# Low parts of the normed input made on GpSimd, and two-bank units 6 to 20 of the up projection where 8 to 18 were

**Profile.** The page is one execution under the profiler, slowest core; times in us unless marked ns, Lnnn a source line. Parts: engine busy times, 40 slices in busy tenths (PEclk is TensorE's granted clock), DMA queues, the critical chain, the costliest instruction groups (busy, mean ns, idle before and its releaser), DMA issues.

```text
span 2056.7 us, 35431 instructions
## 1 busy us (share of the span) xinstructions
PE 2043.4 (99%) x14722; PEld 1925.8 (94%) x14722; DVE 1704.2 (83%) x2507; ACT 1104.8 (54%) x1428; POOL 289.1 (14%) x197
## 2 busy tenths in 40 slices
PE   9999999999999999999999999999999999999998
PEld 9999999899999989979989999899988999989897
DVE  8988899888789988898996669777798996758875
ACT  6887366457756635355455445535346445445542
POOL 0212055000004500001201001510000300000430
PEclk9999999999999999999999999999999999999999
DMA  7563555554235465544555444555554554535543
GB/s 267 196 194 142 185 182 185 186 208 144 103 145 183 160 212 198 184 163 148 202 185 185 164 145 184 180 169 208 184 175 150 185 186 183 185 127 182 186 166 119
DMA packets 58287, 361.74 MB, mean 176 GB/s; under 512 B 6736, under 2 KB 9360, under 8 KB 21136
## 3 DMA queue, kind: packets, MB, share of 16 engines
q1 hardware_dynamic: 58128, 359.48, 49.5%
HBM read 358.37 MB, written 1.08 MB: 175 GB/s over the span
## 4 chain that ended last, share of the span: by engine, by line
PE 87%; DVE 7%; issue 2%; ACT 2%; POOL 1%; DMA 0%; SPq 0%; DVEq 0%; ACTq 0%; POOLq 0%
PE acc L651 47%; PE acc L675 11%; PE acc L658 8%; PE acc L650 7%; PE acc L665 4%; DVE w_lo L1226 2%; ACT w_hi L2217 1%; DVE arena L1720 1%; PE acc L795 1%; PE acc L796 1%; PE acc L797 1%; DVE arena L1466 1%; PE acc L1001 1%; DVE arena L1717 1%; PE pA L1050 1%
## 5 line engine op out<-in xcount | busy, mean ns | idle before, releaser
L651 PE MATMUL acc<-in_both,w_hi 128*128 128x256 f32 x6000 | 1092.9, 285 | 1.8 <-issue 0.7
L651 PE MATMUL acc<-in_both,w_lo 128*128 128x256 f32 x3952 | 947.0, 283 | 0.1
L651 PEld LDWEIGHTS acc<-in_both,w_hi 128*128 128x128 f32 x6000 | 936.9, 192 | 6.8 <-issue 3.3
L1226 DVE TENSOR_TENSOR w_lo<-raw,w_hi 128x2048 fp32r<-128x2048 f32 (+1 forms) x349 | 757.0, 2171 | 127.7 <-ACT w_hi L2217 127.1
L2217 ACT CAST w_hi<-raw 128x2048 fp32r<-128x2048 f32 (+1 forms) x349 | 630.4, 1808 | 229.7 <-PE acc L651 143.8
L651 PEld LDWEIGHTS acc<-in_both,w_lo 128*128 128x128 f32 x3952 | 695.5, 192 | 4.5 <-DVE w_lo L1612 0.3
L2934 POOL TENSOR_TENSOR in_both<-arena,in_both 128x256 fp32r<-128x256 f32 (+1 forms) x112 | 159.4, 1423 | 1145.1 <-ACT in_both L2786 509.1
L675 PE MATMUL acc<-in_both,w_hi 128*128 128x512 f32 x952 | 227.9, 391 | 0.0
L675 PEld LDWEIGHTS acc<-in_both,w_hi 128*128 128x128 f32 x952 | 175.4, 188 | 34.2
L1998 DVE SCALAR_TENSOR_TENSOR arena<-arena,cols 128x256 f32<-128x256 f32 x480 | 200.7, 493 | 0.0
L658 PE MATMUL acc<-in_both,w_hi 128*128 128x512 f32 x704 | 168.9, 391 | 2.2 <-DVE arena L1720 1.4
(11 more groups left out here) (314 smaller groups left out, 1831.0 us busy)
## 6 DMA issues: line engine op xcount, KB each, us to landing
raw<-in_wide SPq DMA_DIRECT2D x285, 1024.0 KB, 4.8
raw<-in_narrow SPq DMA_DIRECT2D x64, 704.0 KB, 4.0
arena<-cs_rows SPq DMA_DIRECT2D x16, 256.0 KB, 4.7
arena<-in_mem SPq DMA_DIRECT2D x3, 1024.0 KB, 6.9
x<-in_x SPq DMA_DIRECT2D x4, 256.0 KB, 6.6
raw<-in_wide SPq DMA_DIRECT2D x2, 512.0 KB, 5.8
tables<-in_tables SPq DMA_DIRECT2D x1, 1024.0 KB, 17.2
arena<-cs_rows SPq DMA_DIRECT2D x16, 64.0 KB, 5.4
```

The lines of the kernel that those rows point to most:

```text
L651: return mm(outs[m], w[:, k, at], moving[:, c, :], start=start, stop=stop)
L1226: tt(w_lo[g % RAW][:, 0:n], raw[g % RAW][:, 0:n], w_hi[g % HI][:, 0:n], ALU.subtract).then_inc(lo_ready, 1)
```

**Starting point.**

| | before |
|---|---|
| time, median of 3 runs | 2057.96 us (2057.04 to 2058.07) |
| span of the profiled execution | 2056.7 us, its own time being 2058.53 us |
| TensorE busy | 2043.4 us (99%) |
| VectorE busy | 1704.2 us (83%) |
| ScalarE busy | 1104.8 us (54%) |
| GpSimd busy | 289.1 us (14%) |
| chain that ended last | TensorE 87%, VectorE 7%, issue 2%, ScalarE 2%, GpSimd 1% |

**Task.**

```python
def _rms_norm(x, w, eps=RMS_EPS):
    xf = x.astype(jnp.float32)
    y = xf * lax.rsqrt(jnp.mean(xf * xf, axis=-1, keepdims=True) + eps)
    return (y * w.astype(jnp.float32)).astype(x.dtype)
...
def _conv_ffn(h, w_up, conv_w, w_down):             # first stack, 2 layers
    u = _causal_depthwise_conv(h @ w_up.astype(h.dtype), conv_w)
    gate, val = u[..., :FFN_DIM], u[..., FFN_DIM:]   # FFN_DIM = 2816
    return (jax.nn.silu(gate) * val) @ w_down.astype(h.dtype)
...
def conv_ffn(h, w_up, ffn_dw_w, ffn_dw_b, w_down):   # second stack, 2 layers
    val, gate = jnp.split(h @ w_up, 2, axis=-1)
    gate = causal_dwconv(gate, ffn_dw_w, ffn_dw_b)
    return (jax.nn.silu(gate) * val) @ w_down
```

**Modification.** The four low-part subtractions of each of seven norms (two up projections of each stack, attention, two mixers) leave VectorE's `norm` for a new GpSimd function at the head of those stages; the first norm of the kernel, that of Mamba, keeps its own on VectorE. The bounds of the two-bank units go from 8 and 19 to 6 and 21, which makes four more units of 22 two-bank ones in each of four up projections, with one ordinary unit left after them; the order of the weight casts ahead of them is cut to match, and the down projection waits for one more freed unit before it starts.

```diff
@@ -65,7 +65,7 @@
 
 
 EARLY = 3
-TWO_FROM, TWO_TO = 8, 19
+TWO_FROM, TWO_TO = 6, 21
 WARM = 20, 8, 2, 5
 
 
@@ -460,7 +460,7 @@
 
             return name == "down" and j < units - 2 or name == "ssm_out" and 2 <= j < units - 1 or name == "ret_out"
 
-        casts_ahead = {0: 4, 1: 5, 2: 6, 4: 7, 5: 8, 7: 9}
+        casts_ahead = {0: 4, 1: 5, 2: 6, 4: 7}
 
         def two_banks(seg, u):
 
@@ -801,7 +801,7 @@
             def project(name, second_half=None, after=None, needs=None, **early):
                 seg, body, _ = units(name, second_half, after, needs, **early)
                 if seg.kind == "pair":
-                    pe.wait_ge(acc_free, seg.base - 2)
+                    pe.wait_ge(acc_free, seg.base - 1)
                 E.sweep(seg, body)
                 return seg
 
@@ -1478,15 +1478,14 @@
 
             def norm(name, nth, chunk0=0):
 
-                seg, half = take.next(), NORM_PIECES // 2
+                seg = take.next()
                 split(2, seg, 2)
                 reciprocal_std(rstd[:])
                 scaled(name, x, rstd, xn, val_ready)
                 scale_unit(seg, nth, 0)
-                low_parts(xn, chunk0, half, DC // NORM_PIECES)
                 scale_unit(seg, nth, 1)
                 split(3, seg, 3)
-                low_parts(xn, chunk0, NORM_PIECES, DC // NORM_PIECES, first=half)
+                E.passed(inh_ready, NORM_PIECES)
 
 
             def conv4(u):
@@ -2556,8 +2555,8 @@
                         act.wait_ge(acc_free, seg.base + u + 1)
                         fn(f_v[:, u % 2, :], f_a[:, u % 2, 1], ACT.Copy, scale=wcol(conv, u * FFN_TAPS + (FC * FFN_TAPS + 2))).then_inc(tap_f, 1)
 
-                    done = (0, 1, 2, 3, 4, 5, 7)
-                    for n in range(6):
+                    done = (0, 1, 2, 3, 5)
+                    for n in range(4):
                         split(n + 4, seg, n + 4)
                         for u in range(done[n], done[n + 1]):
                             silu(u)
@@ -2609,10 +2608,10 @@
                         for m in range(2):
                             copy(f_b[:, u % 2, m, :], two_banks(seg, u)[m][:, T:2 * T]).then_inc(side_b, 1)
 
-                    done = (0, 1, 2, 4, 5, 7)
-                    for n in range(6):
+                    done = (0, 1, 2, 4, 5)
+                    for n in range(4):
                         split(n + 4, seg, n + 4)
-                        for u in range(done[n], done[n + 1] if n < 5 else done[n]):
+                        for u in range(done[n], done[n + 1]):
                             used(u)
                     silu(TWO_FROM - 1)
                     split(TWO_FROM + 2, seg, TWO_FROM + 2)
@@ -2934,6 +2933,14 @@
                     tt(in_lo[:, d, :], src(u, j), in_hi[:, d, :], ALU.subtract).then_inc(gin_ready, 1)
                 E.sweep(seg, body)
 
+            def norm_low_parts(first_piece, chunk0):
+
+                each = DC // NORM_PIECES
+                for n in range(NORM_PIECES):
+                    pool.wait_ge(inh_ready, first_piece + n + 1)
+                    d = slots(chunk0 + n * each, each)
+                    tt(in_lo[:, d, :], xn[:, n * each:(n + 1) * each, :], in_hi[:, d, :], ALU.subtract).then_inc(in_ready, 1)
+
             def ffn(name, n):
                 def multiply(u, j):
 
@@ -2958,6 +2965,7 @@
                 def run():
                     nonlocal seg
                     seg = take.next()
+                    norm_low_parts(piece["norm"][n + 1 if name == "up_a" else 2 * n], 0)
                     low_parts(name, piece["hid"][n], lambda u: bass.ds(u + DC, 1), lambda u, j: f_h[:, j % 2].unsqueeze(1),
                               multiply if name == "up_a" else multiply_sum)
                     skip("down")
@@ -2966,6 +2974,7 @@
 
             def mixer(l):
                 def run():
+                    norm_low_parts(piece["norm"][3 + 2 * l], MIXER_AT)
                     skip("glu", "ret_q", "ret_k", "ret_v")
                     low_parts("ret_g", piece["ret"][l], lambda u: bass.ds(u * 2 + RET_AT, 2), lambda u, j: ret_y[:, bass.ds(u * 2, 2), :])
                     skip("gates", "ret_out", "mem_k")
@@ -2989,7 +2998,11 @@
                     tt(in_lo[:, d, :], xbc[:, 2 * g:2 * g + 2, :], in_hi[:, d, :], ALU.subtract).then_inc(gin_ready, 1)
                 skip("xbc", "z", "ssm_out")
 
-            stages(mamba, ffn("up_a", 0), lambda: skip("att_k", "att_v", "att_q", "att_o"),
+            def attention():
+                norm_low_parts(piece["norms"][0], DC)
+                skip("att_k", "att_v", "att_q", "att_o")
+
+            stages(mamba, ffn("up_a", 0), attention,
                    ffn("up_a", 1), second=lambda l: (mixer(l), lambda: skip("mem_q", "mem_v", "mem_o"),
                                                      ffn("up_b", 2 + l)))
```

**Effect.** New time over old: 1.013, so slower.

| | before | after |
|---|---|---|
| time, median | 2058.02 us (4 runs) | 2084.71 us (2083.25 to 2085.79, 4 runs) |
| ratio to before | | 1.013, 95% interval 1.0118 to 1.0143 |
| span of the profiled execution | 2056.7 us | 2083.7 us |
| TensorE busy | 2043.4 us | 2048.6 us |
| VectorE busy | 1704.2 us | 1725.1 us |

What follows compares the result with a forecast made beforehand. TensorE, busy 99% of the span, was taken as the bound: 2058.0 - 3.0 (pace) + 1.4 (GpSimd's pieces) + 0.4 (unit 6) + 0.4 (down projections) = 2057.2 us. Range 2054.0 to 2061.5 us; no change within 0.2% had 0.77.

Steps and rivals of the forecast that it cites:

- The pace of two-bank units, 3.0 us gained: TensorE, four up projections: sixteen more two-bank units at 5.57 us instead of 5.76 us each save 3.0 us.
- GpSimd's pieces: Seven norms: pieces take about 1.4 us, more beside a split; TensorE waits 0.2 us a norm, 1.4 us in all.
- The waits ahead of the first two-bank unit: Up projections: today 1.4 us in two waits for VectorE's taps; at unit 6, 0.1 us more in each of four.
- The 2.6 us of VectorE's time returned at each norm: Seven norms: VectorE loses four low parts of about 0.65 us each, letting it run ahead towards unit 6.
- The down projection, 0.1 us in each of four: Second unit of each down projection: unit 21's taps come some 0.7 us later, 0.1 us of wait each, 0.4 in all.
- The strongest way to the other side, 2066 us: GpSimd's last piece 1 us late at seven norms, unit 6 waits 1 us more four times; slower by more: 0.15.

**Why the prediction was wrong.**

The forecast was 2057.2 us, no change, from 3.0 us gained and 2.2 us of new waits. Measured were 2084.7 us, against 2058.0 us before.

- **The pace of two-bank units, 3.0 us gained: right.** With the low parts on GpSimd and one input of VectorE's scaling read from PSUM, so that the two do not collide, TensorE was busy 2044.3 us with 15 two-bank units in each up projection and 2042.4 us with 11. The first had the half clock for three stretches of 3.4 us, worth 5.1 us; without them the difference is 3.2 us for the larger number.
- **GpSimd's pieces, "0 to 0.5 us of wait, say 0.2 at each of seven norms": wrong, and the main cause of the loss.** The prediction read in a row that a GpSimd product stands still while a VectorE weight split runs (the row ends that split at 262.58 us, not 262.50, which leaves GpSimd 0.60 us behind it), and asked only when GpSimd would be done. It did not ask the reverse: what a GpSimd instruction does to VectorE. GpSimd's pieces took 1.3 to 1.6 us each and were done at 251.92, well ahead. But three of the four kept VectorE's scaling, which reads two operands from SBUF, standing for about a microsecond each: the eight instructions took 6.37 us instead of 3.26, the fourth piece met the split of unit 3 (3.06 us instead of 2.29), everything behind them on VectorE slipped, and the low weights of unit 3 landed at 254.07 us instead of 251.65. TensorE waited 12.0 us at the seven fourth units. With the low parts moved alone the kernel took 2071.5 us; with the same move but one input of the scaling in PSUM it took 2055.2 us. So the collision, and not the move, cost 16.3 us there; in the whole change the same three lines give 15.2 us back (2084.7 to 2069.5). The Trainium skill has the rule in "SBUF — State Buffer", section "Who interferes with whom": a VectorE instruction with two SBUF inputs contends with a GpSimd instruction that reads SBUF, one with at most one SBUF input (outside the two-port modes) does not, and the port pair that the two share is an exclusive lock. By that rule the moved pieces had to be weighed against the scaling, and the traces agree on both counts: the longest scaling instruction was 1526 ns in the kernel after where the median is 480, and 483 ns at most with that input in PSUM.
- **The waits ahead of the first two-bank unit, today's and "0.1 us more in each of four": wrong by 7.5 us.** The waits went from 2.2 to 10.1 us. A two-bank unit needs the bank of the unit two before it, an ordinary one that of four before, so unit 6 asks for unit 4's bank, while VectorE is still catching up from the norm. It does so slowly: in the second stack its weight splits follow one another every 4.9 us (1264.76 to 1269.67 in the kernel after) against TensorE's 5.76 us a unit, since each stands in a chain of ScalarE's cast, VectorE's split and the product. Two units earlier means two such gains fewer, and the split of unit 7 stands ahead of unit 4's product. With the bounds alone changed the kernel took 2074.9 us and these waits were 14.2 us; with the product put ahead of that split in the second stack it took 2071.2 us and they were 10.4 us. The prediction had the trace for this: TensorE already waited ahead of unit 8, so there was no slack to spend.
- **The 2.6 us of VectorE's time returned at each norm: it never came.** 2.6 us of low parts left VectorE, and 3.1 us of standing still in the scaling came in their place. In the first up projection VectorE came to the taps of unit 0 9.0 us behind the start of the scaling before, and 10.5 us after. With the low parts moved and the scaling's input in PSUM it was 8.0 us, the copy counted in: even there only 1.0 of the 2.6 us came back, as the copy takes 0.43 us and the split of unit 3 is 1.0 us longer beside GpSimd's last pieces. With the two-bank units from 6 on, each of the four waits ahead of unit 6 was then 1.0 us shorter, 10.1 us in all against 14.2 us with the low parts on VectorE.
- **The clock: not thought of, about 8.2 us.** Except in its last 6.8 us, the kernel before ran at the full level. The one after fell to half (1.2 GHz) in each of the four up projections as well, behind waits of 2 us and more or in their last part, for 3.4 or 6.8 us. A wait of TensorE was priced at its own length.
- **The down projection, 0.1 us in each of four: too small.** It was 0.8 us in the two of the first stack, where the last hidden part comes late, and none in the second; 1.6 us in all.
- **The strongest way to the other side, 2066 us**, had the right two places, but 7 us for the norms by late input parts and 4 us for unit 6. It missed the mechanism at the first (the waits were 12.0 us, for late low weights), was short by 4 us at the second, and left out the clock.

The main cause, then: of 26.7 us lost, about 15 us are VectorE and GpSimd excluding one another in the seven norms, with the part of the half clock that hangs on it, and most of the rest is the earlier first two-bank unit, which asks for a bank that VectorE has not freed.

**What to carry to other kernels.**

Before an instruction goes to an idle engine, ask in which memory its operands and those of the instructions beside it lie: here an idle GpSimd was not free, as its subtractions on SBUF stopped VectorE's scaling with two SBUF inputs, and that stood ahead of what TensorE waits for. Where such a pair must overlap, try one operand of the VectorE instruction in PSUM; with the low parts moved alone, a copy of 0.43 us a norm turned a loss of 13.8 us into a gain of 2.6 us. And a wait that the row before already shows, however small, says that there is no slack there: a unit with a stricter buffer rule must not be moved towards it.

**What the runs showed of the hardware.**

- The exclusion works both ways, instruction by instruction. GpSimd's 128x512 subtractions ran at 1.31 us in the median beside the scaling with an input in PSUM, and at 2.31 us in the median (3.36 at most) where they were held back and met weight splits; a VectorE scaling instruction of 0.48 us took up to 1.53 us behind a GpSimd one.
- VectorE's products on a bank and the SBUF deviation, 1.28 us for two, kept their time with a GpSimd piece beside them (249.81 and 250.62 us).
- The granted clock fell after quite short waits, but not after all of like length. In the kernel after, stretches at half clock began in or behind waits of 2.12, 2.03, 3.67 and 3.67 us, while two waits of 2.20 and 2.21 us passed without one at once. With the bounds alone changed, one began behind a wait of 2.10 us and none behind one of 2.88 us; with the product ahead of the split as well it was the other way round. One half-clock stretch of 3.4 us costs 1.7 us, not much less than the shortest wait that it followed.
